# Three reorderings in one decoder layer: samples' rows, the first state, and the routing positions

### Which function is being tuned?

```python
def decoder_layer(x, ...):
    y, ... = hybrid_mixer(rms_norm(x, norm_mix), ...)       # RWKV-7 recurrence beside windowed attention
    x = x + y
    x = x + memory_cross_attention(rms_norm(x, norm_cross), mem_k, mem_v, lp)
    x = x + hierarchical_moe(rms_norm(x, norm_ffn), lp)     # 4 groups of 8 experts, top 2 of the best group

def memory_cross_attention(h, mk, mv, lp):
    q = (h @ lp['w_cq']).reshape(B, T, 4, 128)
    pr = softmax(einsum('bthd,bshd->bhts', q, mk) * 128 ** -0.5)     # 256 memory tokens
    return einsum('bhts,bshd->bthd', pr, mv).reshape(B, T, 512) @ lp['w_co']
```

### What was edited?

In RECUR_ORDER the first state of the last tile, ("S", 3, 0), goes ahead of the second tile's window scores, ("ws", 1, 0), and the second update moves ahead of the first division. In CROSS_ORDER the samples' rows (qb) stand closer together among the queries, and the fourth tile's values (xp 3) leave the list; they are computed in WC_ORDER, behind the output product of tile 0. In the routing the one-hot rows are written twice side by side, so that one product fills both halves of the partitions and 20 products take the place of 40 in the trace; the mask of valid tokens is multiplied into the sum of both choices only; and the gathers wait for the token numbers alone, while the scatters wait for the remaining indices. The load of the first two experts waits for the moved values.

```diff
-RECUR_ORDER += [("ws", 0, 0), ("U", 3, 0), ("we", 0, 0), ("rstd", 0, 0), ("ws", 1, 0), ("S", 3, 0), ("wn", 0, 0),
-                ("U", 3, 1), ("we", 1, 0), ("ws", 2, 0), ("wt", 0, 0), ("Y", 3, 0), ("S", 3, 1), ("rinv", 0, 0),
+RECUR_ORDER += [("ws", 0, 0), ("U", 3, 0), ("we", 0, 0), ("rstd", 0, 0), ("S", 3, 0), ("ws", 1, 0), ("U", 3, 1),
+                ("wn", 0, 0), ("we", 1, 0), ("ws", 2, 0), ("wt", 0, 0), ("Y", 3, 0), ("S", 3, 1), ("rinv", 0, 0),
...
-    ("qrow", 0), ("xs", 0), ("q", 0, 0), ("xs", 1), ("xn", 0), ("qb", 0), ("q", 1, 0), ("xp", 0), ("xn", 1),
-    ("qb", 1), ("q", 2, 0), ("xp", 1), ("qb", 2), ("q", 3, 0), ("xs", 2), ("qb", 3), ("xs", 3), ("xn", 2), ("qb", 4),
-    ("xp", 2), ("xn", 3), ("qb", 5), ("xp", 3), ("qb", 6), ("qb", 7))
+    ("qrow", 0), ("xs", 0), ("q", 0, 0), ("xs", 1), ("xn", 0), ("qb", 0), ("xp", 0), ("qb", 1), ("q", 1, 0), ("xn", 1),
+    ("qb", 2), ("xp", 1), ("qb", 3), ("q", 2, 0), ("qb", 4), ("q", 3, 0), ("xs", 2), ("qb", 5), ("xs", 3), ("xn", 2),
+    ("qb", 6), ("xp", 2), ("xn", 3), ("qb", 7))
...
-WC_ORDER = (0, "csT", 1, "cpT", "co", 2, "coT", 3, 4)
+WC_ORDER = (0, "xp3", "csT", 1, "cpT", "co", 2, "coT", 3, 4)
...
-        in_row = route_region(J * BS).rearrange("p (j r) -> p j r", j=J)
+        in_row = [sel[:, j, :] for j in range(5)] + [route_region(P) for j in range(J - 5)]
...
-            sp.wait_ge(full, place[("qb", 7)] + 1)
+            sp.wait_ge(full, place[("xo", 3)] + 1)
             for i in range(2):
                 load_expert(i, i, s_wgu[i], s_wd[i])
...
+                pool.wait_ge(s_idx, 2)
                 pool.wait_ge(s_ay, b + 1)
                 scatter(yb[b % NB3], halfI[:, b:b + 1], s_ys[b % NB3])
...
                 if t == TILES:
                     done(pe, ("coT", 1))
+                elif t == 1:
+                    done(pe, ("xo", 3))
...
-                for g in range(2):
-                    mm(o[BS * g:BS * g + BS, 0:NBLK], in_row[:, j, :], in_block[:, j, :], j == 0, j == J - 1)
+                mm(o[:, 0:NBLK], in_row[j], in_block[:, j, :], j == 0, j == J - 1)
...
             for step in WC_ORDER:
                 if step == "csT":
                     exps(9, 32, 1, MT, False)
+                elif step == "xp3":
+                    values_copied(3)
...
-            for j in range(2):
-                link(tt(oh[j], oh[j], wide(valid, NE), ALU.mult))
             link(tt(Mk, oh[0], oh[1], ALU.add))
+            link(tt(Mk, Mk, wide(valid, NE), ALU.mult))
...
-                ts(in_row[:, j, :], iota[:, 0:BS], slot[:, j:j + 1], pair_no1[:, j:j + 1], ALU.is_equal, ALU.mult) \
+                ts(in_row[j].rearrange("p (g r) -> p g r", g=2), iota[:, 0:BS].unsqueeze(1).to_broadcast([P, 2, BS]),
+                   slot[:, j:j + 1], pair_no1[:, j:j + 1], ALU.is_equal, ALU.mult) \
                     .then_inc(s_slot, 1)
...
-            ts(tokP[BS:P, :], pidI[BS:P, 1:NE:2], 1, None, ALU.arith_shift_right)
+            ts(tokP[BS:P, :], pidI[BS:P, 1:NE:2], 1, None, ALU.arith_shift_right).then_inc(s_idx, 1)
             link(ts(tokI, pidI, 1, None, ALU.arith_shift_right))
             link(ts(pid, pid, 2.0, upper, ALU.mult, ALU.add))
             dve.tensor_copy(halfI, pid).then_inc(s_idx, 1)
```

More of the change, by code:

```diff
@@ L202, in bank_plan @@
             g += [((step,), "v")]
+        elif step == "xp3":
+            g += [(("xpT", 3, i), "a") for i in range(2)] + [(("xo", 3), "a")]
         elif step == "co":
@@ L1523, in route_logits @@
                 close()
-            done(pe, ("xo", 3))
+            done(pe, ("xo", 2))
             weights_in(pe, ("w_co",))
@@ L1529, in _ @@
                     sample_scores_T()
+                elif step == "xp3":
+                    prompt_values(3)
                 elif step == "cpT":
@@ L1837, in _, with values_copied @@
                 row_norm("wo", t)
+            def values_copied(n):
+                for i in range(2):
+                    o = filled(act, ("xpT", n, i))
+                    act.copy(PTc[:, 2 * i:2 * i + 2, :, :], o[:, :].rearrange("p (n a q) -> p n a q", n=2, a=2)) \
+                        .then_inc(evac["a"], 1)
+                o = filled(act, ("xo", n))
+                t = CROSS_TILES[n]
+                act.copy(yT[:, 0:4, t * P:(t + 1) * P], o[:, :].rearrange("p (c q) -> p c q", c=4)) \
+                    .then_inc(evac["a"], 1)
             for what, n, *half in CROSS_ORDER:
@@ L1854, in _ @@
                 elif what == "xp":
[L1855 to L1862, removed]
+                    values_copied(n)
                 elif what == "qrow":
@@ L2321, in _ @@
                         ins.then_inc(evac["v"], 1)
-                elif step != "co":
+                elif step not in ("co", "xp3"):
                     residual("wc", 5, 3, "xT3", step)
```

### What did one profiled run look like?

One profiled execution on the slowest core, in us unless ns is written; L12 is line 12 of the kernel. 1 busy time (PEld: TensorE's weight loads), 2 busy tenths in 40 slices (PEclk: granted clock), 3 DMA queues, 4 the chain that ended last, 5 costly groups with the idle time before them and its releaser, 6 DMA issues.

```text
span 800.7 us, 16356 instructions
## 1 busy us (share of the span) xinstructions
PE 699.5 (87%) x7084; PEld 531.3 (66%) x7084; DVE 355.3 (44%) x734; ACT 218.9 (27%) x544; POOL 92.3 (12%) x122
## 2 busy tenths in 40 slices
PE   4999999899997989989999998998797279999933
PEld 3884788778887888877956446765346257777711
DVE  4210027996146577466552222445525832222217
ACT  4250113432332222244621011422312012222214
POOL 0100000000276400000000000000000034444210
PEclk9899999999999999995798998996987579999976
DMA  9732313000210100022223703022629669999735
GB/s 313 267 106 86 125 32 126 1 0 1 61 64 4 56 5 4 3 62 71 96 106 89 289 1 106 13 67 80 236 81 396 260 222 408 406 406 405 294 117 228
DMA packets 42493, 113.91 MB, mean 142 GB/s; under 512 B 10187, under 2 KB 12677, under 8 KB 41116
## 3 DMA queue, kind: packets, MB, share of 16 engines
q1 hardware_dynamic: 36964, 102.18, 34.8%
q0 software_dynamic: 4864, 8.53, 2.9%
q10 hardware_dynamic: 592, 2.13, 0.7%
HBM read 105.88 MB, written 16.24 MB: 153 GB/s over the span
## 4 chain that ended last, share of the span: by engine, by line
PE 78%; DVE 13%; DMA 3%; ACT 2%; issue 2%; SPq 0%; POOLq 0%; DVEq 0%
PE bank L905 58%; PE bank L1574 7%; PE bank L909 5%; PE bank L1588 4%; PE bank L1560 3%; DVE arena L2009 1%; PE bank L1582 1%; DMA arena<-pair_d 1%; DMA arena<-in_norm_mix 1%; DVE arena L2146 1%; DVE arena L2473 1%; DMA arena<-hn_d,arena 1%; ACT arena L1767 1%; DMA pair_d<-arena 0%; DVE arena L2465 0%
## 5 line engine op out<-in xcount | busy, mean ns | idle before, releaser
L905 PE MATMUL bank<-arena 64*64 64x64 f32 (+12 forms) x5284 | 529.3, 296 | 54.2 <-DMA arena<-pair_d 11.3
L905 PEld LDWEIGHTS bank<-arena 64*64 64x64 f32 (+5 forms) x5284 | 395.8, 158 | 176.5 <-issue 107.5
L909 PE MATMUL bank<-arena 128*128 128x128 f32 (+5 forms) x392 | 55.8, 293 | 23.7 <-DMA arena<-in_norm_mix 10.4
L909 PEld LDWEIGHTS bank<-arena 128*128 128x128 f32 (+5 forms) x392 | 48.9, 164 | 36.7 <-DMA arena<-in_norm_mix 10.4
L1574 PEld LDWEIGHTS bank<-arena 128*64 128x64 f32 x1024 | 57.5, 136 | 19.8 <-issue 19.8
L1574 PE MATMUL bank<-arena 128*64 128x128 f32 x1024 | 62.4, 273 | 0.0
L861 POOL DMA_INDIRECT arena<-hn_d,arena x16 | 16.7, 1043 | 393.4 <-DVE arena L2412 372.8
L2433 DVE TENSOR_TENSOR arena<-bank,arena 128x512 f32<-128x512 f32 x32 | 22.2, 692 | 54.0 <-PE bank L1560 54.0
L1679 ACT COPY arena<-bank 128x260 f32<-128x260 f32 x40 | 15.0, 375 | 109.9 <-PE bank L905 109.9
L1783 ACT COPY arena<-bank 128x256 f32<-128x256 f32 x56 | 20.8, 372 | 66.8 <-PE bank L905 65.3
L865 POOL DMA_INDIRECT pair_d<-arena x32 | 31.8, 993 | 60.2 <-ACT arena L1892 53.2
(11 more groups left out here) (241 smaller groups left out, 538.0 us busy)
## 6 DMA issues: line engine op xcount, KB each, us to landing
arena<-in_w_exp_gate SPq DMA_DIRECT2D x32, 512.0 KB, 11.0
arena<-in_w_exp_up SPq DMA_DIRECT2D x32, 512.0 KB, 13.0
arena<-in_w_exp_down SPq DMA_DIRECT2D x32, 512.0 KB, 14.1
arena<-in_w_in SPq DMA_DIRECT2D x5, 2048.0 KB, 9.2
arena<-in_x_prompt SPq DMA_DIRECT2D x8, 512.0 KB, 6.2
arena<-in_w_out SPq DMA_DIRECT2D x2, 2048.0 KB, 7.9
arena<-in_cache_mem_k SPq DMA_DIRECT2D x8, 512.0 KB, 7.5
arena<-in_cache_mem_v SPq DMA_DIRECT2D x8, 512.0 KB, 3.7
```

The costliest lines, as they stand in the source:

```text
L905: last[0] = pe.matmul(out, lhsT, rhs, start=start, stop=stop, skip_group_check=True)
L909: last[0] = pe.transpose(out, in_, ident[0:n, 0:n])
```

### How long did it take before?

| | before |
|---|---|
| time, median of 3 | 804.76 us (803.42 to 805.93) |
| profiled execution, its time | 802.58 us |
| its span | 800.7 us |
| TensorE busy | 699.5 us, 87% of the span |
| VectorE busy | 355.3 us, 44% |
| ScalarE busy | 218.9 us, 27% |
| GpSimd busy | 92.3 us, 12% |
| chain that ended last, TensorE | 78% |
| chain that ended last, VectorE | 13% |
| mean granted TensorE clock | 0.912 |

### What was expected?

TensorE was taken to set the end at all three places. Terms -1.5 + 3 - 0.8 gave +0.7 us, and -0.9 for a possibly shorter slow stretch: 804.6 us, no change, range 797 to 811 us.

### What happened to the run time?

Change in run time: +0.91%.

| | before | after |
|---|---|---|
| time, median of 13 runs each | 803.42 us (796.97 to 806.69) | 807.55 us (804.26 to 810.20) |
| ratio after / before, 95% interval | | 1.0091 [1.006, 1.0121] |
| profiled execution, its time | 802.58 us | 807.25 us |
| its span | 800.7 us | 805.4 us |

The medians are 4.1 us apart and the profiled spans 4.7 us. The kernel before spreads over some 10 us between runs, so the ratio with its interval is the firmer statement of direction, and the two traces are what follows the microseconds. All times and ratios are of executions in the fast state; on the chip of the first four experiments that leaves 12 of 19 of the kernel before (792.00 to 803.73 us; the others took 804.17 to 808.00).

What follows compares the result with a forecast made beforehand.

Steps and rivals of the forecast that it cites:

- the chance that a slow stretch in the recurrence shortens: End of the recurrence: the slow stretch after the first state may shorten; entered in the sum as -0.9 us.
- 2 to 4 us lost: Cross-attention: two longer TensorE waits, some of it perhaps hidden; entered in the sum as +3 us.
- about 1 us: Cross-attention: the first tile's transposes lose the query product that covered their softmax, about 1 us more lost.
- about 3 us added: Cross-attention: last tile's values wait for ScalarE's copies behind the row norm's squares and table load; about 3 us added.
- some of this would be hidden: Cross-attention: some of the added waiting may be hidden, leaving 2 to 4 us lost.
- the strongest way to slower: Cross-attention: a second half-speed stretch, set off by the new wait behind the first output product; 811 us.
- 1 to 2 us: End of the recurrence: first state ahead of the window scores shortens TensorE's 4.50 us wait; 1 to 2 us saved.
- does not vanish, it shrinks: End of the recurrence: TensorE's 4.50 us wait becomes a shorter one for the previous update's eviction.
- in most cases: End of the recurrence: the 32 products after the first state update, at half pace before, mostly stay so.
- some 3 us: End of the recurrence: estimated wait of the state's products for the eviction of the update before them.
- 0.5 to 1 us saved: Routing: fewer products, gathers starting about 0.7 us earlier and a shorter mask (0.3 us) save 0.5 to 1 us together.
- perhaps 0.3 us: Routing: twenty one-hot products in place of forty save perhaps 0.3 us, with doubled rows costing VectorE as much or more.

Runs made afterwards that it cites:

- the first four experiments: Changed kernel with one query product back (807.40 us), last tile's values back (802.44), whole old cross-attention order (799.73); kernel before with only the new cross-attention order (809.84).

### Why was the prediction wrong?

The forecast was 804.6 us and no change, a sum of -1.5 us for the recurrence, +3 for the cross-attention, -0.8 for the routing and -0.9 for the chance that a slow stretch in the recurrence shortens. Measured were 807.55 us, inside the range of 797 to 811, and a ratio of 1.0091 [1.006, 1.0121], slower. By the two traces the parts gave -2.9, +7.5 and -0.3 us.

**The main cause.** The new order of the cross-attention costs TensorE two waits, and behind the first of them stands a stretch at half clock. From the first query product to the second output product the stage took 78.13 us before and 85.60 after, more than the whole difference of the spans (4.7 us). The first tile's transposes lost the query product that stood in front of them and waited 1.35 us for VectorE's division; the 36 products behind ran for 12.34 us, where 34 of them took 6.75 before. That is the wait and, by an estimate with 0.43 us for each of the two more products, 4.7 us of lost pace. The last tile's values, now behind the first output product, waited 3.65 us for ScalarE's copies, where they waited 0.67. Part of the pace is given back, as a slow stretch behind the third tile's wait, in both kernels, was shorter after. Over the whole stage the same 294 products kept TensorE busy 74.83 us in place of 71.93, and it stood still 10.77 us in place of 6.20: 2.9 us of pace and 4.6 us of waits. With the first two divisions covered by query products again and the last values put back, and all else left new, the stage took 78.76 us and the kernel 800.36 us.

**How it splits.** With the last values put back ahead of the output product, and the divisions left uncovered, the stage took 82.33 us: 4.2 us over the kernel before, 1.4 of it waits and 2.8 pace. With the first two divisions covered again, and the last values left late, it took 82.71 us: 4.6 us over, 3.8 of it waits and 0.8 pace; 0.9 us of these waits is a longer wait of the third tile. With both put right it took 78.76 us, 0.6 us over, which is what the denser rows cost. So each of the two moves costs 3 to 4 us by itself, the first mostly by pace and the second mostly by its wait, and neither is the whole. Each figure is from one trace; two traces with the same order of this stage agreed within 0.3 us.

**The step that failed** is the term "2 to 4 us lost" for the cross-attention, 3 in the sum; it measured 7.5 us. Both waits were foreseen, one as "about 1 us" (1.35 measured), the other as "about 3 us added" (2.98 measured). That some of this would be hidden did not come true: TensorE stood still 4.6 us longer. What the term put at nothing is the pace behind the first wait: 2.9 us over the whole stage, 2.8 where only that wait was new. The forecast priced a wait at its own length, and named a half-speed stretch only as the strongest way to slower, and only behind the other wait. There a slow stretch did come, but a short one: behind the 3.65 us the 16 products of the last values took 3.27 us, where those of the second tile took 2.1 in the same trace (begun at 528.92 us, evicted from 531.00), and the second output product after them took 7.14 us, 7.04 before.

The Trainium skill, page "TensorE: Matmul & The Clock Gate", section "HAM oscillation — how this bites in real kernels", says that waits between bursts of products can put the array back to half rate, so that the next burst starts slow; the waits of its example are some 3 to 5 us long. This case agrees that a burst behind a wait can be slow, and differs in what wait it took: a granted clock of 0.64 stands over the 13 us from 515 to 528 us, behind the wait of 1.35 us, and one of 0.84 over the 11 us from 568 to 579 us, behind that of 3.65 us. The shorter wait had the longer slow stretch, so its length alone did not tell the cost.

**The recurrence** was forecast at 1 to 2 us, by a wait that "does not vanish, it shrinks", with the products behind at half pace "in most cases", and 0.9 us more for the chance that this slow stretch shortens. It gave 2.9 us. The wait did shrink, from 4.50 to 3.03 us ("some 3 us" was the estimate), yet the shorter wait was not the gain. The half-clock stretch started earlier, so that the window scores fell into it, and the transposes of the first tile's window weights came later (at 370.76 instead of 368.66 us). It also ended earlier: from 374 to 392 us the granted clock was 0.97 after and 0.64 before, as the rows of both kernels show here, and 162 products took 8.22 us in place of 13.73.

```profile
374.00:392.00 18.00, 18.00 (x156) 0.64 0.48 176
```

is the kernel before, and

```profile
374.00:392.00 18.00, 16.87 (x226) 0.97 0.50 183
```

the kernel after (columns as above: length, TensorE's busy time and products, granted clock). With this the kernel after came 4.47 us ahead; 1.6 us of it went again in 88 products just behind, which took 10.30 us in place of 8.74. So the forecast had the right sign, and the main reason for it was the term it held to be only a chance. Nor is the gain there in every execution: in five of six traces with the new order of the recurrence the part from VectorE's first eviction ahead of the last tile's updates to the first query product took 136.60 to 136.89 us, in the sixth 139.92, beside 139.78 in the kernel before. In the runs' times it stays below the spread: with the old order of the cross-attention and all else new the kernel took 799.73 us, beside 801.57 for the kernel before on the same chip, ratio 1.0000 [0.9948, 1.0053].

**The routing** was forecast at 0.5 to 1 us saved and gave 0.29. The gathers did start 0.72 us earlier and the shorter mask saved 0.36 us. The 20 products in place of 40 were forecast to come out even, with "perhaps 0.3 us" saved on TensorE and "as much or more" lost on VectorE, and they cost 0.72 us from the first write to the eviction: VectorE's writes took longer, and TensorE fell further behind the last of them, 0.96 in place of 0.56 us. That took back all that the earlier gathers gave.

**What stays open.** Why the slow stretch behind the shorter wait was the longer one was not isolated; no run held the wait and changed only the work in front of it. In front of the first slow products TensorE did nothing but eight transposes for 3.2 us, so the 1.35 us are not all of its pause from other products; whether that matters was not tried. Nor is it known why the kernel before spreads between 792 and 804 us from run to run: only one of its runs has a trace.

### What carries over to other kernels?

An ordered list that several engines share hides what each step was covering: before a product is moved away, ask which division or copy ran behind it, and follow the hole, since one product put back can merely move it to the next tile. Price a new wait on TensorE with the products behind it at either clock, not by its own length, and read the granted clock by stretch in both traces. And a copy that moves behind a row norm on the same engine inherits the norm's squares and its table load, even if it needs neither.

### What did the runs show of the hardware that was not expected?

A wait of 1.35 us was followed by products that took 12.34 us in place of some 7.6, with a granted clock of 0.64 over 13 us, while behind a wait of 3.65 us in the same stage it was 0.84 over 11 us and 16 products took 3.27 us in place of 2.1. Twenty products with 128 columns of weights took longer (4.47 us) than forty with 64 (3.77 us) at the same granted clock of 0.50, both fed by VectorE writes that came 0.41 and 0.38 us apart; 0.4 of the 0.7 us came behind the last write. In the recurrence the wait of 3.03 us came with a slow stretch that was over by about 375 us, the wait of 4.50 us with one that lasted to about 387 us, by an estimate from the granted clock of 0.97 and 0.64 between 374 and 392 us. After the shorter wait the clock fell once more, to 0.50 from 392 to 398 us; from 388 to 402 us it was 0.76, in the kernel before 0.88.
